# First two heads' keys, queries and decays loaded on ScalarE's queue at the end of the projection

## What was changed

The six loads of the first unit leave SP's list in `hgrn` and stand in ScalarE's list in `project`, between the last sigmoid and the four evictions of the last chunk. `hq`, `hf` and `hk` are given fixed places from the start of the operand area on, so that the keys and queries of the two heads fall on places of `hc_lo` and `hc_hi` that the last chunk's first four products read, and the decays on two that its seventh and its first read; the waits on `u_ready` say so. The waits on `u_stored` and `sg_stored` say that what is loaded has been stored. The loads count on the semaphores that `stick` uses later for its own first loads, so those waits shift by constants.

```diff
@@ -679,6 +679,20 @@
                         round_h(nc, act, pt, 1, 0)
                     shape(n, 2)
                     shape(n, 3)
+                for q in range(4):
+                    for e in range(2):
+                        last = max((v for (n, r), v in u_st.items() if r == q and n % 2 == e), default=0)
+                        act.wait_ge(u_stored[q][e], 16 * last)
+                for e in range(2):
+                    act.wait_ge(sg_stored[e], 16 * max(v for (n, q), v in sg_st.items() if q % 2 == e))
+                done = NP7 * (NT - 1)
+                for e in range(2):
+                    rows = slice(e * P, (e + 1) * P)
+                    act.wait_ge(u_ready, done + 4)
+                    act.dma_start(first["k"][:, e, :], scr["gf"][1][rows, :]).then_inc(first["qk_in"][e], 16)
+                    act.dma_start(first["q"][:, 2 + e, :], scr["gq"][0][rows, :]).then_inc(first["qk_in"][e], 16)
+                    act.wait_ge(u_ready, done + 7)
+                    act.dma_start(first["f"][:, e, :], scr["gf"][0][rows, :]).then_inc(first["f_in"][e], 16)
                 for q in turns(NT - 1):
                     turned(NT - 1, q)
 
-def hgrn(nc, io, keep, ahead, scr, o_scr):
+def hgrn(nc, io, keep, first, ahead, scr, o_scr):
...
-        q = m.sb("hq", [P, 6, SEQ])
-        f = m.sb("hf", [P, 2, SEQ])
-        k = m.sb("hk", [P, 4, SEQ])
+        q, f, k = (first[x] for x in "qfk")
+        m.sb("qfk_home", [P, 12 * SEQ])
...
                 sp.dma_start(mask[:, :, :], io["mask"]).then_inc(mask_in, 16)
-                for e in range(2):
-                    load_k(0, e)
-                    load_q(0, e)
-                    load_f(0, e)
...
-                    if s == 0:
-                        pe.wait_ge(k_in[e], 16 * (u + 1))
-                        pe.wait_ge(q_in[e], 16 * (u + 1))
+                    if (u, s) == (0, 0):
+                        pe.wait_ge(ahead["q_in"][e], 32)
+                    elif s == 0:
+                        pe.wait_ge(k_in[e], 16 * u)
+                        pe.wait_ge(q_in[e], 16 * u)
...
                     if s == 0:
-                        dve.wait_ge(f_in[e], 16 * (u + 1))
+                        if u == 0:
+                            dve.wait_ge(ahead["k_in"][e], 16)
+                        else:
+                            dve.wait_ge(f_in[e], 16 * u)
...
-                        pe.wait_ge(k_in[b], i * 32 + 32 * (n // PP + 1))
-                        pe.wait_ge(q_in[b], i * 32 + 32 * (n // PP + 1))
+                        pe.wait_ge(k_in[b], i * 32 + (32 * (n // PP + 1) + 16))
+                        pe.wait_ge(q_in[b], i * 32 + (32 * (n // PP + 1) + 32))
...
+        base = nc.sbuf_base
+        ahead = {
+            "q": nc.alloc_sbuf_tensor_at("aq", [P, 2, 2, SEQ], F32R, offset=base),
+            "k": nc.alloc_sbuf_tensor_at("ak", [P, 2, 2, SEQ], F32R, offset=base + 4 * SEQ * 4),
+            "q_in": [m.sem(f"aq_in{h}") for h in range(2)],
+            "k_in": [m.sem(f"ak_in{b}") for b in range(2)],
+            "later_in": m.sem("later_in"),
+        }
+        first = {
+            "q": nc.alloc_sbuf_tensor_at("hq", [P, 6, SEQ], F32, offset=base),
+            "f": nc.alloc_sbuf_tensor_at("hf", [P, 2, SEQ], F32, offset=base + 6 * SEQ * 4),
+            "k": nc.alloc_sbuf_tensor_at("hk", [P, 4, SEQ], F32, offset=base + 8 * SEQ * 4),
+            "qk_in": ahead["q_in"],
+            "f_in": ahead["k_in"],
+        }
...
-            project(nc, io, keep, pt, scr, h_scr)
-        base = nc.sbuf_base
-        ahead = {
-            "q": nc.alloc_sbuf_tensor_at("aq", [P, 2, 2, SEQ], F32R, offset=base),
-            "k": nc.alloc_sbuf_tensor_at("ak", [P, 2, 2, SEQ], F32R, offset=base + 4 * SEQ * 4),
-            "q_in": [m.sem(f"aq_in{h}") for h in range(2)],
-            "k_in": [m.sem(f"ak_in{b}") for b in range(2)],
-            "later_in": m.sem("later_in"),
-        }
-        hgrn(nc, io, keep, ahead, scr, o_scr)
+            project(nc, io, keep, pt, scr, h_scr, first)
+        hgrn(nc, io, keep, first, ahead, scr, o_scr)
```

More of the change, by code:

```diff
@@ L438, with project @@
         ("gi", False, 2), ("gg", False, 3), ("sv", False, 6), ("sg", False, 7)]
-def project(nc, io, keep, pt, scr, h_scr):
+def project(nc, io, keep, pt, scr, h_scr, first):
     with ExitStack() as stack:
```

## What the kernel has to compute

```python
    h = rms_norm(x, norm_g[layer]) * (1.0 + scale[:, None, :]) + shift[:, None, :]
    u = h @ w_in[layer]
    a_q, a_f, a_i, a_g, b_q, b_k, b_v, b_g = jnp.split(u, IN_OFFSETS, axis=-1)
    o_a = hgrn2_mixer(a_q, a_f, a_i, lower_bounds[layer])
...
    # in hgrn2_mixer, per chunk, f the decay and k = 1 - f
    bc = jnp.cumsum(to_chunks(log_f, HGRN_DK), axis=3)
...
        scores = jnp.einsum('bhtd,bhsd,bhtsd->bhts', q_, k_, decay)
        o = (jnp.einsum('bhts,bhsv->bhtv', scores, i_)
             + jnp.einsum('bhtd,bhdv->bhtv', q_ * jnp.exp(b_), state))
        state = jnp.exp(b_last)[..., None] * state + jnp.einsum('bhsd,bhsv->bhdv', k_dec, i_)
```

## Where the time went without the edit

| | |
|---|---|
| median of three runs | 2816.73 us (2812.48 to 2817.53) |
| the profiled execution, its own time | 2811.06 us |
| its span, first to last instruction | 2809.2 us |
| mean granted clock of TensorE | 0.977 of full speed |
| TensorE busy with matmuls | 2638.2 us, 94% of the span |
| VectorE busy | 1845.5 us, 66% |
| ScalarE busy | 1249.3 us, 44% |
| DMA moved | 345.70 MB, 123 GB/s on average |
| share of 16 DMA engines: SP's queue, ScalarE's queue | 36.9%, 0.1% |

### Its profile

The page is one execution under the profiler, slowest core; times in us unless marked ns, Lnnn a source line. Parts: engine busy times, 40 slices in busy tenths (PEclk is TensorE's granted clock), DMA queues, the critical chain, the costliest instruction groups (busy, mean ns, idle before and its releaser), DMA issues. The chain is left out here.

```text
span 2809.2 us, 56154 instructions
## 1 busy us (share of the span) xinstructions
PE 2638.2 (94%) x23456; PEld 2261.9 (81%) x23456; DVE 1845.5 (66%) x1931; ACT 1249.3 (44%) x1772; POOL 368.4 (13%) x266
## 2 busy tenths in 40 slices
PE   7899999999899999999958887999999999799998
PEld 6787888888678788888847876998989998578887
DVE  4756553555755554445479985999999999554442
ACT  5434333433433333343302334888888888311110
POOL 1322222223232322232100000000000000000000
PEclk9999999999999999999989998999999999899999
DMA  8344553333434553333263538122331310622221
GB/s 323 135 135 151 170 160 90 98 109 95 143 128 144 171 165 113 113 91 98 83 236 121 182 98 287 62 73 82 107 107 62 107 47 17 217 98 90 88 87 42
DMA packets 236016, 345.70 MB, mean 123 GB/s; under 512 B 10880, under 2 KB 175104, under 8 KB 216832
## 3 DMA queue, kind: packets, MB, share of 16 engines
q1 hardware_dynamic: 235328, 341.70, 36.9%
q10 hardware_dynamic: 448, 0.53, 0.1%
HBM read 220.55 MB, written 121.63 MB: 122 GB/s over the span
## 5 line engine op out<-in xcount | busy, mean ns | idle before, releaser
L586 PE MATMUL b_ps<-hc_hi,w 128*128 128x512 f32 x3584 | 929.4, 395 | 30.8 <-DVE u L742 13.6
L586 PEld LDWEIGHTS b_ps<-hc_hi,w 128*128 128x128 f32 x3584 | 665.9, 189 | 170.8 <-issue 19.6
L586 PE MATMUL b_ps<-hc_lo,w 128*128 128x512 f32 x1792 | 484.3, 392 | 0.0
L742 DVE TENSOR_TENSOR u<-b_ps,u 128x512 f32<-128x512 f32 x320 | 220.3, 688 | 349.4 <-PE b_ps L586 348.9
L586 PEld LDWEIGHTS b_ps<-hc_lo,w 128*128 128x128 f32 x1792 | 339.0, 189 | 73.3
L1565 DVE TENSOR_TENSOR_SCAN run<-akeep,later_row 128x1024 f32<-128x1024 f32 x144 | 320.7, 2269 | 2.9 <-ACT akeep L1534 2.9
L1534 ACT ACTIVATE akeep<-z_ps 128x1024 f32<-128x1024 f32 x272 | 279.6, 1029 | 70.8 <-PE z_ps L1447 70.4
L1565 DVE TENSOR_TENSOR_SCAN run<-akeep,run,later_row 128x1024 f32<-128x1024 f32 x128 | 293.2, 2332 | 10.1 <-ACT akeep L1534 9.9
L1524 ACT ACTIVATE wt<-t_ps 128x1024 f32<-128x1024 f32 x272 | 279.4, 1027 | 25.3 <-PE t_ps L1461 23.8
L1477 PE MATMUL o_ps<-wt,ad 128*64 128x128 f32 x4352 | 268.0, 276 | 0.0
L1447 PE MATMUL z_ps<-ak,aq 64*128 64x512 f32 (+3 forms) x1920 | 242.4, 381 | 7.4 <-ACTq L1506 5.7
(11 more groups left out here) (165 smaller groups left out, 3133.9 us busy)
## 6 DMA issues: line engine op xcount, KB each, us to landing
w_raw<-in_w_in SPq DMA_DIRECT2D x64, 1024.0 KB, 6.0
o<-s_o SPq DMA_DIRECT2D x16, 1024.0 KB, 6.6
h_raw<-in_w_ada SPq DMA_DIRECT2D x8, 1024.0 KB, 7.5
xg<-in_x SPq DMA_DIRECT2D x4, 2048.0 KB, 15.1
s_gq<-u SPq DMA_DIRECT2D x32, 256.0 KB, 4.8
s_gf<-u SPq DMA_DIRECT2D x32, 256.0 KB, 3.6
s_gk<-sg SPq DMA_DIRECT2D x32, 256.0 KB, 4.1
s_qhi<-sg SPq DMA_DIRECT2D x32, 256.0 KB, 4.5
```

Of the source, the lines that this page charges most:

```text
L586: mm = nc.tensor.matmul(bank[:, :], wt[:, n % 2, j, k * P:(k + 1) * P], ht[:, j, k * 512:(k + 1) * 512], start=(j < 4 and c == 0), stop=(c ...
L742: nc.vector.tensor_tensor(dst, bank[:, :], add, ALU.add).then_inc(sum_ready, 1)
```

## Timing with the edit

The kernel needs nearly the same time, 0.26% more.

The change makes the kernel slower: 2817.55 us in the median of 20 runs (2814.37 to 2825.41) beside 2810.89 us of 20 runs of the kernel before (2806.93 to 2817.53), a ratio of 1.0026 with a 95% interval of 1.0018 to 1.0033, or about 7 us. The three runs shown before the prediction lay high for the kernel before. The profiled execution took 2815.82 us, its span 2813.9 us, 4.7 us more than before.

What follows compares the result with a forecast made beforehand. VectorE was taken to bound the kernel behind the border, without slack, so border delay counts fully. Border +16.0 and pauses -8.8 made +7.2 us: profiled 2811.06 to 2818.3 us, median forecast 2823.9 us, range 2813 to 2828.

Steps and rivals of the forecast that it cites:

- The pauses: VectorE's idle 5.36 and 3.44 us before the two heads' first levels, behind the border of projection and HGRN2, vanish: -8.8 us.
- ScalarE's six issues: On ScalarE at the projection's end, issuing six loads ahead of the evictions delays the first eviction by 3.0 us.
- Packet for packet: At the last stores, engines alternate single packets between queues: 10.8 us of data per store instead of 0.9; chance 0.73.
- unhindered store: Rival at the border: stores pass the loads freely, border +3.0 us, total -5.8 us, 2810.9 us; chance 0.13.
- equal bytes: Rival at the border: queues share by bytes, border +6.1, total -2.7 us, 2814.0 us; chance 0.12, including something between.
- The first store lands 12.1 us after its issue: First of the projection's last four stores, issued at 1408.6, lands at 1420.7: 1.3 us not data plus 10.8 us data.
- The second store and the border: Second store lands at 1424.7 as loads end, delaying the fourth store: border +16.0 us, bounds 13.5 and 18.5.
- Half clock costs nothing: TensorE's 3.7 us first levels at half clock, behind the border, hide beside VectorE's zeroing and 4.6 us on the other head.
- The third rival: TensorE's half clock lasts into later HGRN2 levels: 0.6 us for each of some ten, +6 us on top, 2830; chance 0.02.
- The sum: Whole kernel: border +16.0 and pauses -8.8 give +7.2 us, bounds +4.7 and +9.7.
- The level: Whole kernel: forecast median 2823.9 us, built on the earlier three-run median of 2816.73 us.

Runs made afterwards that it cites:

- large store packets: Against the changed kernel: the last four stores go in 2 KB packets, not 512 B, into a scratch copied into place later; 2813.54 us, ratio 1.0007.
- two loads: Against the changed kernel: only head 0's keys and queries stay in ScalarE's early place, the rest behind the last store on SP, mask on ScalarE; 2813.04 us, ratio 1.0009.
- behind the evictions: Against the changed kernel: the six loads stay on ScalarE's queue but are issued behind the four evictions; 2811.98 us, ratio 1.0003.

## Review

### Why the prediction was right

The forecast was +7.2 us, and the runs show +7.3 (5.1 to 9.3) by their ratio. By its steps:

- **The pauses, -8.8 us.** Right to the digit: neither is there, and the distance from the first zeroing to head 1's first multiplication is 11.04 us (34.13 - 23.09) instead of 19.84 (27.80 - 7.96), and the zeroing starts at 1428.27, near the 1428 that was to show it.
- **ScalarE's six issues, +3.0 us.** The first eviction stands 3.53 us behind the sigmoid instead of 0.53. The issues alone, tried by themselves, make 2.7.
- **Packet for packet.** Right: 112 and 111 packets, one for one in the engine's sequence, and the large store packets turn 14.0 us into 7.2. The rivals of an unhindered store and of equal bytes fall with that. The Trainium skill ("DMA: Bandwidth & Descriptors", section "Queues, rings and completion order") speaks of turns of some 9 to 17 descriptors; in this trace a turn is one packet of 8 KB or 512 B (112 beside 111 from 1416 to 1418). By either, as said ahead, the sum is the same.
- **The first store lands 12.1 us after its issue.** It took 14.0 us, 1.9 us more. The 1.3 us that I took from a store alone for all that isn't data was short, since the first packet came 3.55 us after the issue, 2.6 us later than alone. The data took a little less than the 10.8 us: 10.4 us from the first packet (1412.88) to the landing, and 9.3 and 9.5 us from the first to the last of the 32 packets on two engines that can be followed so far, since 28 packets of 8 KB and three of 4 B passed between them, not 32 of 8 KB. The text had named the late start and put it at nothing in the sum, and so it was: the border hangs on the second store. The distance of the last two evictions from the first two, given as some 10 us, is 14.65 us; by the text's own times it was 12.7.
- **The second store and the border, +16.0 us.** The second store landed at 1424.40. From 1424.7, which moves to 1425.4 with a sigmoid 0.72 us later, that is 1.0 us earlier, and the border's 15.13 for 16.0 us is this term: six loads and two stores on the same engines ended a little sooner than I had added up. It lies within the bounds (13.5 to 18.5). This term would come out the same if the stores had been held until the loads were through; that they were not is shown by the counts and by the large store packets, not by the time.
- **Half clock costs nothing.** Right for the first levels. The third rival's condition came in part: the granted clock was 0.72 from 1429 to 1432, while TensorE worked without a gap, and fell back: 0.65 from 1432 to 1450, 1.00 in that stretch before, with three levels of 3.68 us instead of 2.1. TensorE waited for VectorE ahead of each (5.30, 0.83, 0.90 us): they lie beside 4.51 us (1439.31 to 1443.82) and then 3.99 us (1443.82 to 1447.81) of VectorE's work on the other head, and fit there. From 1451.42 on a level took 2.09 us again, before the levels came in which VectorE spends 3.1 us on a head; so that rival's 0.6 us for each of those was not put to the test.
- **The sum.** 15.13 - 8.8 = +6.33 us in the trace. The profiled span grew by 4.7 us only: the sigmoid came 0.72 us later, and from head 1's first multiplication to the end it took 1374.6 us instead of 1376.9. In the ten experiments that stretch took 1372.4 to 1382.4 us, so 2.3 us of it say nothing of the change.
- **The level.** The median came out at 2817.55 us for 2823.9 us, because I built on three runs whose median lay 5.8 us above that of twenty; the difference that I forecast was right within 1 us, by luck so closely, since the interval of the runs is 4 us wide.

### What to carry to other kernels

A prefetch on a second queue is free only if nothing that somebody waits for is issued behind it: here 6 MB of early loads saved 8.8 us of waiting and cost 15 us, 3 of them for the issues ahead of ScalarE's work and 12 on two 256 KB stores, because the engines gave each queue one packet in turn and the load's were sixteen times as large. Ask of every early load which small transfer lies on the path while it moves, and move the load to a place where that is none, ahead of the last stores by its own length or behind them: the same loads, split up so, gained 6 to 8 us. Where neither can be had, larger packets for the small transfer take back part of the loss.

### What the runs showed of the hardware

- A store issued while another queue's loads are in the engines doesn't join the turns at once. Its first packet came 3.55 us after its issue in the changed kernel, 4.53 us with two loads, 3.41 us with large store packets and 3.89 us behind the evictions, instead of 0.91 us alone; in the sequence above twenty packets of the loads' queue pass first, some thirteen of them after the store's issue. Why was not tried.
- An issue can hold its engine up for as long as the transfers take: 1.3 to 2.1 us each, from the third in a row, for loads of 512 KB in packets of 512 B, where the changed kernel's loads of 128 packets of 8 KB took 0.34 to 0.66 us.
- One packet of 16 KB on the queue whose kind is `instruction` took an engine 1.0 to 1.5 us, and in the three traces where it fell among the last four stores, one of them landed in 4.1 to 4.5 us instead of 2.2 to 2.4.
- TensorE's clock rose within the first levels, which ran without a gap (0.72 from 1429 to 1432), and was at half again after a gap of 5.30 us, at no cost here.
